# RMS norm sums: squares kept in f32, added by fours on GpSimd, and two ones matmuls a token group instead of eight

**Profiler page.** The page is one execution under the profiler, slowest core; times in us unless marked ns, Lnnn a source line. Parts: engine busy times, 40 slices in busy tenths (PEclk is TensorE's granted clock), DMA queues, the critical chain, the costliest instruction groups (busy, mean ns, idle before and its releaser), DMA issues.

```text
span 3605.4 us, 54399 instructions; the slowest of 8 cores (3597.8 to 3605.4 us)
## 1 busy us (share of the span) xinstructions
PE 3331.2 (92%) x18587; PEld 1625.1 (45%) x18920; DVE 1495.7 (41%) x2411; ACT 1802.1 (50%) x2783; POOL 782.6 (22%) x947
## 2 busy tenths in 40 slices
PE   6899889999989889999999768999998998899999
PEld 3555334444444434444445323444445554344444
DVE  5566352123456443222165477211156774431222
ACT  5677554432457455323547644244337885544322
POOL 4678110000122101000010031000017882110000
PEclk8999999999999999999999979999999999999999
DMA  6231124433120023333245403343321221133233
GB/s 147 35 44 25 24 26 57 59 38 48 21 36 13 13 30 47 47 47 42 30 76 116 93 1 47 47 56 39 41 30 25 34 27 24 24 42 41 37 40 106
DMA packets 259881, 160.05 MB, mean 44 GB/s; under 512 B 4768, under 2 KB 248736, under 8 KB 259616
## 3 DMA queue, kind: packets, MB, share of 16 engines
q0 software_dynamic: 225888, 116.24, 26.0%
q1 hardware_dynamic: 33728, 40.31, 3.6%
HBM read 255.98 MB, written 16.78 MB: 76 GB/s over the span
## 4 chain that ended last, share of the span: by engine, by line
PE 76%; DVE 8%; ACT 7%; issue 6%; POOL 1%; DMA 1%; DVEq 0%; ACTq 0%; POOLq 0%; SPq 0%
PE ps L429 72%; DVE hT L504 2%; DVE scr L1237 2%; ACT scr L1144 1%; ACT scr L1146 1%; PE ps L484 1%; PE ps L1417 1%; ACT scr L1138 1%; ACT mixT L1134 1%; DVE xT L768 1%; POOL scr L1328 1%; DVE mixT L700 1%; ACT scr L678 1%; ACT scr L681 1%; DMA wslot<-wup 1%
## 5 line engine op out<-in xcount | busy, mean ns | idle before, releaser
L429 PE MATMUL ps<-hT,wslot 128*128 128x512 bf16 x6691 | 1521.1, 381 | 67.2 <-DVE mixT L700 37.9
L429 PE MATMUL ps<-mixT,wslot 128*128 128x512 bf16 (+1 forms) x4547 | 1061.5, 380 | 46.8 <-DVE xT L768 11.3
L429 PEld LDWEIGHTS ps<-hT,wslot 128*128 128x128 bf16 x6880 | 663.8, 98 | 838.0 <-issue 89.3
L828 DVE TENSOR_TENSOR xT<-ps,xT 128x512 f32<-128x512 f32 x512 | 351.8, 691 | 1191.2 <-PE ps L429 1191.2
L809 ACT ACTIVATE scr<-ps 128x512 f32<-128x512 f32 x512 | 305.1, 596 | 867.3 <-PE ps L429 865.4
L429 PEld LDWEIGHTS ps<-mixT,wslot 128*128 128x128 bf16 x4640 | 453.3, 98 | 595.3 <-issue 64.3
L429 PE MATMUL ps<-scr,wslot 128*128 128x512 bf16 (+1 forms) x1102 | 271.6, 370 | 1.0
L811 ACT ACTIVATE mixT<-scr 128x512 bf16<-128x512 f32 x384 | 241.7, 629 | 36.1 <-ACT scr L809 1.1
L416 POOL DMA_DIRECT2D wslot<-wdn x64 | 56.1, 877 | 734.3 <-PE ps L429 734.3
L416 POOL DMA_DIRECT2D wslot<-wup x64 | 56.4, 881 | 622.3 <-PE ps L429 579.4
L429 PEld LDWEIGHTS ps<-scr,wslot 128*128 128x128 bf16 x1120 | 109.6, 98 | 123.2
(11 more groups left out here) (165 smaller groups left out, 3431.2 us busy)
## 6 DMA issues: line engine op xcount, KB each, us to landing
wslot<-wup POOLq DMA_DIRECT2D x64, 512.0 KB, 5.9
wslot<-wdn POOLq DMA_DIRECT2D x64, 512.0 KB, 6.5
wslot<-win POOLq DMA_DIRECT2D x53, 512.0 KB, 7.7
wslot<-wout POOLq DMA_DIRECT2D x24, 512.0 KB, 6.0
xT<-x SPq DMA_DIRECT2D x8, 1024.0 KB, 20.4
wslot<-wkv POOLq DMA_DIRECT2D x16, 512.0 KB, 6.6
y<-xT SPq DMA_DIRECT2D x6, 1024.0 KB, 4.2
ud<-scr SPq DMA_DIRECT2D x8, 512.0 KB, 7.1
```

Of the source, the lines that this page charges most:

```text
L429: ins = pe.e.matmul(out, a, b, start=i == 0, stop=i == len(pairs) - 1)
L828: dve.e.tensor_tensor(xT[:, o, gs(g)], ps[:, mlp_bank["dn", l, hp, o, g], :], xT[:, o, gs(g)], ALU.add).then_inc(*up("dnadd", (l, hp, o, g)))
```

**Timings so far.**

| what | value |
|---|---|
| time, median of 3 runs | 3612.05 us |
| span of the profiled execution, slowest core | 3605.4 us |
| its PE (TensorE) busy | 3331.2 us, 92% |
| DVE (VectorE) busy | 1495.7 us, 41% |
| ACT (ScalarE) busy | 1802.1 us, 50% |
| POOL (GpSimd) busy | 782.6 us, 22% |
| chain that ended last | PE 76%, DVE 8%, ACT 7%, issue 6%, POOL 1%, DMA 1% |

**Reference program.**

```python
def rms_norm(x, g):
    xf = x.astype(jnp.float32)
    y = xf * lax.rsqrt(jnp.mean(xf * xf, axis=-1, keepdims=True) + RMS_EPS)
    return (y * g.astype(jnp.float32)).astype(x.dtype)
...
    for layer in range(DEPTH):
        ...
        h = rms_norm(x, norm_mix_g[layer])
        ...
            proj = h @ a_w_in[idx]
        ...
        x = x + jnp.concatenate([mix, xa], axis=-1) @ w_out
        h2 = rms_norm(x, norm_mlp_g[layer])
        x = x + squared_relu_mlp(h2, mlp_w_up[layer], mlp_w_down[layer])
    return x
```

**Modification.** Except for the norm of layer 0's input, which keeps the old form under new names (n0_...), ScalarE now squares all eight chunks into f32 buffers: eight buffers for w = 0, four for w = 1, where chunks 4 to 7 reuse them. GpSimd adds each four chunks with three adds (two pairs in f32, then their sum in bf16), and TensorE sums the two results with two matmuls. The sums of groups 0 to 2 of the MLP norm move from ahead of opx unit 4 to ahead of unit 7, that of group 3 from ahead of up unit 2 to ahead of unit 5. The fourth group's mixer norm moves from the mixer's step 0 to step 1, on TensorE, ScalarE and VectorE. The bf16 fours for w = 0 take up part of mixT block 7, and rs moves from block 2 to block 4.

```diff
+    def nm_rsb(w, g):
+        return sc(24576 + 2048 * (g % 2), [GS], F32) if w else mx(4, 2048 * (g % 2), [GS], F32)
...
+    NSQ = (8, 4)
+
+    def nm_sqb(w, c):
+        return sc(16384 + 2048 * (c % 4), [GS], F32) if w else mx(0, 2048 * c, [GS], F32)
+
+    def nm_four(w, q):
+        return sc(14336 + 1024 * q, [GS], BF16) if w else mx(7, 2048 + 1024 * q, [GS], BF16)
+
+    def nm_sq_act(act, l, w, g):
+        for c in range(8):
+            act.wait_ge(*x_ready(l, w, g, c))
+            if c >= NSQ[w]:
+                act.wait_ge(*at("nfour", (l, w, g, 0)))
+            elif g > 0:
+                act.wait_ge(*at("nfour", (l, w, g - 1, c // 4 if NSQ[w] == 8 else 1)))
+            act.e.activation(nm_sqb(w, c), xT[:, c, gs(g)], AF.Square).then_inc(*up("nsqA", (l, w, g, c)))
+
+    def nm_sum_pool(pool, l, w, g, q):
+        for p in (2 * q, 2 * q + 1):
+            a, b = nm_sqb(w, 2 * p), nm_sqb(w, 2 * p + 1)
+            pool.wait_ge(*at("nsqA", (l, w, g, 2 * p + 1)))
+            pool.e.tensor_tensor(a, a, b, ALU.add).then_inc(*up("npair", (l, w, g, p)))
         if g > 0:
             pool.wait_ge(*at("pe_nss", (l, w, g - 1)))
-        for c in NPOOL:
-            pool.wait_ge(*x_ready(l, w, g, c))
-            pool.e.tensor_tensor(sq[:, c, :], xT[:, c, gs(g)], xT[:, c, gs(g)], ALU.mult).then_inc(
-                *up("nsqP", (l, w, g, c)))
+        pool.wait_ge(*at("npair", (l, w, g, 2 * q + 1)))
+        pool.e.tensor_tensor(nm_four(w, q), nm_sqb(w, 4 * q), nm_sqb(w, 4 * q + 2), ALU.add).then_inc(
+            *up("nfour", (l, w, g, q)))
+
+    def nm_sums_pool(pool, l, w, g):
+        for q in range(2):
+            nm_sum_pool(pool, l, w, g, q)
     def nm_pe(pe, l, w, g, b):
-        sq, _ = nm_bufs(w, g)
         pe.wait_ge(*hold(b, "nLn", (l, w, g)))
-        for c in range(8):
-            pe.wait_ge(*at("nsqP" if c in NPOOL else "nsqA", (l, w, g, c)))
-            ins = pe.e.matmul(ps[:, b, :], onesb, sq[:, c, :], start=c == 0, stop=c == 7)
+        for q in range(2):
+            pe.wait_ge(*at("nfour", (l, w, g, q)))
+            ins = pe.e.matmul(ps[:, b, :], onesb, nm_four(w, q), start=q == 0, stop=q == 1)
         ins.then_inc(*up("pe_nss", (l, w, g)))
         nm_bank[l, w, g] = b
 
...
     def op_and_mlp_pe(pe, l):
         for g in range(NG):
             for o in range(8):
-                if g > 0 and o == 4:
+                if g > 0 and o == 7:
                     nm_pe(pe, l, 1, g - 1, next_bank())
                 opx_pe(pe, l, g, o)
         for hp in range(4):
             for n, (j, g) in enumerate(up_order(hp)):
-                if hp == 0 and n == 2:
+                if hp == 0 and n == 5:
                     nm_pe(pe, l, 1, 3, next_bank())
                 up_pe(pe, l, hp, j, g)
                 if hp == 1 and l + 1 < DEPTH:
...
@@ -858,7 +898,7 @@
                 nm_rs_act(act, l, 1, g - 1)
         for hp in range(4):
             for n, (j, g) in enumerate(up_order(hp)):
-                if hp == 0 and n == 1:
+                if hp == 0 and n == 4:
                     nm_rs_act(act, l, 1, 3)
                 up_act(act, l, hp, j, g)
                 if l == 0 and hp == 3 and n % 4 == 3:
@@ -896,11 +936,11 @@
     def op_and_mlp_pool(pool, l):
         for g in range(NG):
             load_until(pool, "pe_opx", (l, g, 0))
-            nm_sq_pool(pool, l, 1, g)
+            nm_sums_pool(pool, l, 1, g)
         load_until(pool, "pe_up", (l, 3, 7, 3))
         if l + 1 < DEPTH:
             for g in range(NG):
-                nm_sq_pool(pool, l + 1, 0, g)
+                nm_sums_pool(pool, l + 1, 0, g)
             load_until(pool, "pe_dn", (l, 3, 7, 3))
 
     def op_and_mlp_sp(sp, l):
...
+                if l > 0 and i == 1:
+                    nm_pe(pe, l, 0, 3, BO_)
...
-            if l > 0 and i == 0:
-                nm_pe(pe, l, 0, 3, BO_)
...
-            if l > 0 and i == 0:
-                nm_rs_act(act, l, 0, 3)
...
-            if l > 0 and i == 0:
+            if l > 0 and i == 1:
                 nm_h_dve(dve, l, 0, 3)
...
```

More of the change, by code:

```diff
@@ L452, in x_ready, with n0_sq_act @@
         return at("x%d" % (2 * g + c // 4), 0)
[L454 to L457, removed]
+    def nm_rsb(w, g):
+        return sc(24576 + 2048 * (g % 2), [GS], F32) if w else mx(4, 2048 * (g % 2), [GS], F32)
+    n0_sq = mx(0, 0, [8, GS], BF16)
     NPOOL = (2, 5)
-    def nm_sq_act(act, l, w, g):
-        sq, _ = nm_bufs(w, g)
+    def n0_sq_act(act, g):
@@ L463, in nm_sq_act @@
         if g > 0:
-            act.wait_ge(*at("pe_nss", (l, w, g - 1)))
+            act.wait_ge(*at("pe_nss", (0, 0, g - 1)))
         for c in range(8):
             if c not in NPOOL:
[L467 to L471, removed]
+                act.wait_ge(*at("x%d" % (2 * g + c // 4), 0))
+                act.e.activation(n0_sq[:, c, :], xT[:, c, gs(g)], AF.Square).then_inc(*up("nsqA", (0, 0, g, c)))
@@ new lines, in n0_sq_pool, with n0_pe @@
+    def n0_sq_pool(pool, g):
+        if g > 0:
+            pool.wait_ge(*at("pe_nss", (0, 0, g - 1)))
+        for c in NPOOL:
+            pool.wait_ge(*at("x%d" % (2 * g + c // 4), 0))
+            pool.e.tensor_tensor(n0_sq[:, c, :], xT[:, c, gs(g)], xT[:, c, gs(g)], ALU.mult).then_inc(
+                *up("nsqP", (0, 0, g, c)))
+    def n0_pe(pe, g, b):
+        pe.wait_ge(*hold(b, "nLn", (0, 0, g)))
+        for c in range(8):
+            pe.wait_ge(*at("nsqP" if c in NPOOL else "nsqA", (0, 0, g, c)))
+            ins = pe.e.matmul(ps[:, b, :], onesb, n0_sq[:, c, :], start=c == 0, stop=c == 7)
+        ins.then_inc(*up("pe_nss", (0, 0, g)))
+        nm_bank[0, 0, g] = b
@@ L490, in nm_rs_act @@
     def nm_rs_act(act, l, w, g):
-        _, rs = nm_bufs(w, g)
+        rs = nm_rsb(w, g)
         act.wait_ge(*at("pe_nss", (l, w, g)))
@@ L1038, in hg_pe @@
                 if l == 0 and i < 3:
-                    nm_pe(pe, 0, 0, i + 1, BO_)
+                    n0_pe(pe, i + 1, BO_)
             else:
@@ L1125, in hg_act @@
             if l == 0 and i < 3:
-                nm_sq_act(act, 0, 0, i + 1)
+                n0_sq_act(act, i + 1)
                 nm_rs_act(act, 0, 0, i + 1)
@@ L1134, in hg_act @@
                 act.e.activation(fg, ps[:, BF_:BF_ + 2, :], AF.Exp, scale=-1.0).then_inc(*up("hE1", (l, i)))
+                if l > 0 and i == 1:
+                    nm_rs_act(act, l, 0, 3)
             if 0 <= i - 2 < NU:
@@ L1276, in hg_pool @@
             if l == 0 and i < 3:
-                nm_sq_pool(pool, 0, 0, i + 1)
+                n0_sq_pool(pool, i + 1)
             if 2 <= i <= NU + 1:
@@ L1453, in sw_pe @@
                 proj(pe, i % 2, wtile(wi), c0, g).then_inc(*up("pe_sP", (l, i)))
+                if i == 1:
+                    nm_pe(pe, l, 0, 3, 7)
                 if i >= 4 and (i - 4) % 8 == 7:
@@ L1492, in sw_pe @@
                 sw_out_pe(pe, l, v, 0)
-            if i == 0:
-                nm_pe(pe, l, 0, 3, 7)
         for b in (0, 1):
@@ L1636, in cv_pe @@
                 proj(pe, 1, wtile(wi), 128, g).then_inc(*up("pe_gate", n))
+                if n == 1:
+                    nm_pe(pe, l, 0, 3, 7)
             if not odd and 0 <= j - 1 < 16:
@@ L1660, in cv_pe @@
                 xa_P_pe(pe, l, j)
-            if n == 0:
-                nm_pe(pe, l, 0, 3, 7)
     def cv_act(act, l):
@@ L1896, in _ @@
             pe.wait_ge(*at("cstb", 0))
-            nm_pe(pe, 0, 0, 0, BO_)
+            n0_pe(pe, 0, BO_)
             for l in range(DEPTH):
@@ L1916, in _ @@
             sink_act(act)
-            nm_sq_act(act, 0, 0, 0)
+            n0_sq_act(act, 0)
             nm_rs_act(act, 0, 0, 0)
@@ L1957, in _ @@
             load(pool, 1)
-            nm_sq_pool(pool, 0, 0, 0)
+            n0_sq_pool(pool, 0)
             load(pool, NSLOT - 1)
```

**Predicted.** TensorE was taken to bound most of the kernel, though it waits in the four out-projection stages. 3612 + 36 (tile waits) - 16 (down-projections) - 4 (mixer starts) = 3628 us; predicted 3627 us, range 3600 to 3648.

**After the run.** Slower: a run takes 1.9% more time than it did.

| | before | after |
|---|---|---|
| time, median | 3611.97 us | 3679.45 us |
| ratio after / before | | 1.0188, 95% interval 1.0171 to 1.0205 |
| span of the slowest core | 3605.4 us | 3678.2 us |
| mean granted clock of TensorE, slowest core | 0.983 | 0.970 |
| TensorE busy | 3331.2 us | 3352.8 us |

The account below looks back on a forecast made before the run.

Parts of the forecast that it names:

- the loop of four buffers: Out-projection stages: four square buffers make ScalarE wait for two dependent GpSimd adds; each group's cycle grows by 2.4 us.
- the tile behind the sums: Out-projection stages: fourth up tile's load issues behind GpSimd's last sum; TensorE loses 9.5 or about 8.5 us per layer.
- how much later that load leaves: Out-projection stages: GpSimd issues the fourth up tile's load at 545.7 us instead of 536.22.
- Wrong term 1: Out-projection stages, between ScalarE's squares: two dependent GpSimd adds priced at 1.06 us each.
- Missing term 2: Out-projection stages: no slowing of VectorE's multiplies beside GpSimd's adds was counted.
- Missing term 3: Out-projection stages: only TensorE's waits were counted, 36 us in all; no matmuls at a lower clock.
- Wrong term 4: Ends of the down-projections, where TensorE is busy: 12 groups gain 12 x 6 x 0.219 = 15.8 us.
- the start of the mixers: Start of three mixers: placing the fourth norm a unit later gains 1 to 2 us each, 4 us together.
- The stated way to the other side: Out-projection stages: fourth up tile lands with slack, or squares don't pace the stage; old length stays, total 3587 us.

**Why the direction was right and the size wrong.**

The main cause: in the MLP norm the sums went from TensorE, which was standing still part of that stage anyway, to GpSimd adds of 1.27 us, which sit in a loop with ScalarE, slow VectorE down, and delay the load of a weight tile that TensorE then waits for. With the old MLP norm put back, and the new mixer norm kept, the kernel took 3612.2 us, 1.0009 of the kernel before. With the adds cut to 64 of 512 columns (the sums of the others left out) and all else left as it was, it took 3627.8 us, 1.0028 of the kernel before. The changed kernel took 3679.5 us, the kernel before 3612.0 us.

- **Right: the loop of four buffers.** The forecast said that ScalarE, after four squares, waits for two dependent GpSimd adds, so that each group's cycle grows. In the trace ScalarE waits 2.96 us at this place. With eight buffers the cycle fell from 16.06 to 14.42 us, and the four stages together got back 25 us on the median core.
- **Right: the tile behind the sums.** The forecast had the load of the fourth up tile leave GpSimd only after the last sum, and TensorE wait for it. It left at 553.19 us, and TensorE waited 8.1, 7.3, 5.8 and 4.7 us in the four layers. With that load issued ahead of the last sums the stages got back 27 us. With eight buffers and the earlier load together, 12 of 62.5 us stay.
- **The step that failed: how much later that load leaves.** The forecast had it 9.5 us later: 1.8 for the first group and 2.4 for one longer cycle, then 5.3 more between the start of the last residual adds and the load. That gave 36 us for the four stages. On core 6 in layer 0, counted from the start of the stage, it left 15.2 us later: 4.7 for the first group, 3.8 for the cycle, and 6.8 from the start of the last residual adds to the load. The first group was underpriced most. ScalarE forms its rs only behind the squares of the next group, so the loop with GpSimd had been run through for both groups by then. In the four layers the load left 15.2, 16.4, 14.1 and 15.2 us later, TensorE began to read the tile 62.6 us later in sum, and 8.6 us of slow matmuls came behind: core 6 lost 71.2 us in the four stages, the median core 62.5. The next two points are terms of that delay; the third came on top.
- **Wrong term 1: the GpSimd add.** It was priced at 1.06 us from an add of the same shape. The adds of two whole f32 tiles took 1.26 to 1.28 us alone, and 1.5 us beside VectorE. The row used had an operand that repeats one value along 64 columns: same shape in the profile, other data. The Trainium skill, "GPSIMD Engine Reference", section "Elementwise — side-by-side cycle accounting", gives 2.6 cycles an element for a two-input add, by an estimate 512 x 2.6 / 1.2 = 1109 ns before any fixed cost; the measured 1.27 us would leave some 0.16 us of fixed cost, while the row with the repeated operand, 1.06 us, lies below that estimate.
- **Missing term 2: VectorE beside GpSimd.** The forecast took VectorE's eight multiplies at 5.39 us. They take 6.40 us when one add falls on them and 7.50 us when three do. It is not a general slowing: single multiplies take a microsecond more and the others stay at 0.74. The rows give min/median/max ns of the multiplies of the MLP norm, first before, then after:

```profile
L504 DVE SCALAR_TENSOR_TENSOR hT<-xT,vec,scr x128: 743/745/754, 513.8 to 3172.8; 128x512 bf16<-128x512 f32 x128
```

```profile
L544 DVE SCALAR_TENSOR_TENSOR hT<-xT,vec,scr x128: 737/740/1765, 519.2 to 3241.5; 128x512 bf16<-128x512 f32 x128
```

  The forecast cycle was 12.3 + 2.4 = 14.7 us. The measured one, 16.06, has this 1.0 us and 0.35 us of longer adds on top. The residual adds, whose first input comes from PSUM, didn't suffer (0.68 us in both traces). The Trainium skill, "SBUF — State Buffer", section "Who interferes with whom", says: "A DVE instruction with two SBUF inputs contends with a GpSimd instruction that reads SBUF". The trace agrees: the multiply that met a running add took up to 1765 ns against 740, and the add 1.53 us against 1.27.
- **Missing term 3: TensorE's clock.** The forecast counted only idle time. In the four stages the granted clock was 1.00 before and 0.85 to 0.88 after, and part of the matmuls behind the new waits started every 0.427 instead of every 0.216 us. In layer 0's stage on core 6 the account of TensorE's time closes: waits 21.8 instead of 4.7 us, that is 17.1 more; 24 ones matmuls less, 5.2 us; 41 instead of 7 matmuls at the lower clock, 34 x 0.211 = 7.2 us. Sum 19.1 us, measured 19.5. Over the four stages this core had 159 such matmuls instead of 15, about 30 us of matmul time. Most of that didn't lengthen the kernel: the load leaves by the loop of VectorE, ScalarE and GpSimd, and from the first multiplies on none of these waits for a matmul, so what ran slowly before the tile landed only shortened TensorE's next wait. What came on top are the matmuls behind the tile's landing, 2.5 us in layer 0 and 8.6 us in the four. With the load issued ahead of the last sums this core got back 35.2 us, the 26.0 us of tile waits and these 8.6.
- **Wrong term 4: the gain at the down-projections.** 15.8 us was counted for 12 groups. The fourth group's sum lies in the next mixer, so only nine groups are at the busy place: 9 x 6 x 0.219 = 11.8 us, and the traces show 3.9 us at each of three places, as that gives.
- **Wrong sign: the start of the mixers.** The later place of the fourth norm was forecast to bring 4 us. The starts lost about 13 us. In layer 1, GpSimd's sums delay its weight loads and a memset that ScalarE waits 7.00 us for. Moving that norm back gave about 5 us of it by the traces; the rest is not divided.
- **The stated way to the other side didn't happen.** It needed a tile that lands with slack, or squares that don't pace the stage. Both were shown false: taking either away from the changed kernel gives 25 to 27 us back.

With the old MLP norm and the new mixer norm the gain of 12 us and the loss of 13 us cancel: 1.0009 of the time before (0.9986 to 1.0031).

**What to carry to other kernels.**

Before work is moved off the engine with the largest busy share, look at the stage: where that engine waits for others, its work costs nothing, and the same sum on GpSimd (1.27 us an add here, six for six matmuls of 0.22 us) lands on the path. If an engine also issues the weight loads, ask which loads queue behind the new work, and when they are needed. Follow the new order of an engine through two groups, not one: here the first group's delay was the term that was furthest off (1.8 us for 4.7). Price a new wait of TensorE that nothing else hides with the matmuls that run slowly behind it, and an add or multiply by a row with the same operands, not only the same shape.

**What was not expected of the hardware.**

- TensorE's granted clock fell in every one of the four stages, on all eight cores (17 to 31 us at the lower level for a stage, 0 to 7 before the change). In layer 0 on core 6 it was low from 521.5 to 531.7, from 538.5 to 545.4 and from 559.0 to 569.2 us, around waits of 1.46 and 4.71, of 4.75 and of 8.14 us. Before the change this core's waits in the stage were 1.29, 1.87 and 1.48 us, and the clock stayed at 1.00.
- One f32 add on GpSimd made a single VectorE multiply take 1.76 instead of 0.74 us, and was itself slowed from 1.27 to 1.53 us.
- With eight buffers, cores 4 and 5 had a granted clock of 0.81 for about 130 us at a time, in a stretch where TensorE had no gaps and started a matmul every 0.264 us; the other six cores ran nearly all of it at 1.00. With the fourth mixer norm moved back, cores 4 to 7 did so for 142 to 148 us. No run here shows what sets it off.
